# A gather pipeline with the second table 16 rows behind the first instead of 32, and four weight slots moved into row buffers

## The chip, the cores and the metric

One core of one Trainium2 chip runs the whole kernel. The metric is the device time of one execution in microseconds (us); lower is better.

## What is computed

Two blocks of a mixed model on 256 tokens of width 1024 in float32. The change acts in the last large stage, a mixture of 16,384 single-row experts. Each token scores keys, picks 128 experts (8 heads of 16), dots its input with the chosen rows of the first table `u`, and sums the chosen rows of the second table `v` with the results as weights:

```python
def peer(h, w_query, sub_keys, expert_u, expert_v):
    q = (h @ w_query).reshape(B, S, PEER_HEADS, 2, PEER_HALF)
    sc = jnp.einsum('bshcd,hckd->bshck', q, sub_keys)
    sv, si = lax.top_k(sc, PEER_TOPK)
    ...
    gate = jax.nn.softmax(top_s.astype(jnp.float32), axis=-1).astype(h.dtype)
    ...
    def one_block(args):                       # 128 tokens
        xt, et, gt = args
        u = expert_u[et]
        v = expert_v[et]
        act = jax.nn.gelu(jnp.einsum('tnd,td->tn', u, xt)) * gt
        return jnp.einsum('tn,tnd->td', act, v)
```

## The kernel before

The tokens lie in two tiles of 128 partitions. For each tile and each of its 128 picks, one indirect DMA gathers a row of 1024 floats per partition (0.524 MB), from `u` (kind 0) and from `v` (kind 1): 512 gathers in all, issued one after the other by GpSimd in the order of `GATHERS`, into 16 row buffers used in turn. A step is 32 picks (two heads): the first 32 gathers are `u` rows, after which `u` and `v` rows alternate, `v` being 32 rows behind. VectorE dots the `u` rows and also chooses the picks of the next step in three parts (`choose`); ScalarE makes a diagonal matrix of each `v` row's weights, and TensorE adds the row with it into `M`; in the last step VectorE adds every second `v` row. The query weights come as eight slots of 1.05 MB through a ring of four slots that SyncE loads, with four slots of the closing gate (`ple`) behind them; the queries of the second tile, and slots 4 to 7 of both, are computed while the first rows are gathered. Eight of the row buffers (`late`) lie in memory that holds split weights until the output product before this stage is done.

Of the kernel before, what the change touches and what calls it, by code (L numbers as in the profile page):

```python
# [39 lines left out]
GBUF = 16  # L40
EARLY_ROWS = 6
HEADS = 2
SLICE = HEADS * PK
# [38 lines left out]
def starts(table):  # L82
    out, at = {}, 0
    for name, n in table:
# [28 lines left out]
WITHIN = {("down0", 5): ("ada0e", 1)}  # L113
LATER = {unit for unit in WITHIN.values()}
AHEAD = {("ada0e", 0): ("down0", 2), ("ada1c", 0): ("b_u", 1), ("ada1f", 0): ("b_v", 2), ("ada1d", 0): ("b_out", 1),
         ("ada1e", 0): ("up1", 1)}
# [10 lines left out]
def ring_order():  # L127

    order = [(name, j) for name, j, _ in OPENING]
    for name, n in RUN:  # L130
        for i in range(n):
            if (name, i) in AHEAD:
                later, count = AHEAD[name, i]
                order += [(later, j) for j in range(count) if (later, j) not in order]
            if name != "ada0z" and (name, i) not in SIDE and (name, i) not in LATER and (name, i) != ("out", 1):
                for j in (2 * i, 2 * i + 1):
                    if (name, j) in WITHIN:
                        unit, k = WITHIN[name, j]
                        order += [(unit, 2 * k), (unit, 2 * k + 1)]
                    if (name, j) not in order:  # L140
                        order.append((name, j))
    return order
# [17 lines left out]
def signal(name, i):  # L160
# [7 lines left out]
    if name in SPLIT:  # L168
# [4 lines left out]

GATHERS = [(kind, q // SLICES, q % SLICES * SLICE + n) for step in range(STEPS + 1) for n in range(SLICE)
           for kind, q in ((0, step), (1, step - 1)) if 0 <= q < STEPS]
PLACE = {row: g for g, row in enumerate(GATHERS)}


def by_pe(row):

    kind, t, n = row
    return kind == 1 and not (t == TT - 1 and n >= NSEL - SLICE and n % 2 == 0)


READ = [sum(not by_pe(row) for row in GATHERS[:g + 1]) for g in range(len(GATHERS))]
SUMMED = [sum(by_pe(row) for row in GATHERS[:g + 1]) for g in range(len(GATHERS))]


# [36 lines left out]
def build(nc, A, out):  # L225
    with ExitStack() as ctx:
# [179 lines left out]
        rowbufs += [carve(late, 512 * k, (2, 512)) for k in range(0, 16, 2)]  # L406
        rowbufs += [carve(arena, 10240 + k, (2, 512)) for k in (0, D)]
        diags = cB
        eqc = carve(modf, 4096, (H, PK, PK))
# [65 lines left out]
        def _(sp):  # L475
            sp.dma_start(ccol, A["c"]).then_inc(sem("l_c"), 16)
            for h, (name, j) in enumerate(ORDER):
# [17 lines left out]
                if name in LONG or name in WIDE:  # L495
                    dst = dst.rearrange("p (h n) -> p h n", h=2)
                sp.dma_start(dst, slot_source(A["wpack"], name, j)).then_inc(raw_full[SLOT[h]], 16)
                if (name, j) == ("out", 1):
                    n = TURN0["conv_tok"] + 1
                    sp.wait_ge(t_free[n % 2], n // 2 + 1)  # L500
                    for i in range(2):
                        sp.dma_start(staged_raw[i].rearrange("p (h n) -> p h n", h=2),
                                     slot_source(A["wpack"], "out", 2 + i)).then_inc(sem("side_full"), 16)
# [17 lines left out]
        def _(pool):  # L521
# [66 lines left out]
            for g, row in enumerate(GATHERS):  # L588
# [6 lines left out]
                elif kind == 0 and n % SLICE == 0:  # L595
                    pool.wait_ge(sem("eidx_ready"), t * SLICES + n // SLICE + 1 + 2 * (t + n > 0))
                if g >= GBUF:
                    what, count = row_used(GATHERS[g - GBUF])
                    pool.wait_ge(sem(what), count)
                j = g % GBUF  # L600
                nc.gpsimd.indirect_dma_start(  # L601
# [6 lines left out]
        def _(act):  # L608
# [334 lines left out]
            def queries(e):  # L943
                if e < 2:
                    act.wait_ge(sem("query_made"), e + 1)
                else:
                    h = RAW["peer_q", (1, 3, 4, 5, 6, 7)[e - 2]]
                    act.wait_ge(raw_free[SLOT[h]], USE[h] + 1)
                if e < 4:
                    t, s, j = e // 2, e % 2, 2 * (e == 0)  # L950
                    dst = pqT[:, 4 * s + j:4 * s + 4, t * P:(t + 1) * P]
                    src = T[:, e % 2, j * P:]
                else:
                    dst, src = pqT[:, 2 * e:2 * e + 2, :], T[:, e % 2, :]
                nc.scalar.activation(dst, src.rearrange("p (c n) -> p c n", n=P if e < 4 else TOK),
                                     ACT.Copy).then_inc(sem("query_read"), 1)
# [16 lines left out]

            def expert_gelu(q):
                t, s = divmod(q, SLICES)
                act.wait_ge(sem("row_read"), READ[PLACE[0, t, (s + 1) * SLICE - 1]])
                n = slice(s * SLICE, (s + 1) * SLICE)
                nc.scalar.activation(actv[:, t, n], dots[:, t, n], ACT.Gelu_apprx_tanh).then_inc(sem("gelu"), 1)

            def spread(q, first=0, last=SLICE):  # L980

                t, s = divmod(q, SLICES)
                act.wait_ge(sem("weighted"), q + 1)
                for n in range(s * SLICE + first, s * SLICE + last):
# [34 lines left out]
            for e in range(STEPS):  # L1019
                queries(e)  # L1020
                if e in (0, 1):
                    sub_scores(e)
                    if e == 1:
                        expert_columns()
                elif e == 3:
                    gate_exp(0)
                elif e == 5:
                    gate_exp(1)
                elif e in (6, 7):
                    sub_scores(e - 4)  # L1030
            for q in range(SLICES, STEPS):
                if q == 6:
                    expert_gelu(0)
                sub_scores(q)
            for q in range(STEPS):
                if 0 < q < STEPS - 1:
                    gate_exp(q + 1)
                if q:
                    expert_gelu(q)
                if q == SLICES:  # L1040
                    spread(q, 0, DIAGS)
                    embed_square(0)
                    spread(q, DIAGS)
                else:
                    spread(q)
                if q == SLICES + 1:
# [6 lines left out]
        def _(pe):  # L1053
# [581 lines left out]
            def query(dst, slot, c, t=None):  # L1635

                w = raw(RAW["peer_q", slot])
                part = slice(0, TOK) if t is None else slice(t * P, (t + 1) * P)
# [42 lines left out]
            for e in range(4, STEPS):  # L1681
                bank_read(e)
                for c in range(2):
                    ins = query(T[:, e % 2, c * TOK:(c + 1) * TOK], e, c)
                release(ins, e)
                if e >= 6:
# [5 lines left out]
            def sum_row(t, n):  # L1692

                g = PLACE[1, t, n]
                k = SUMMED[g] - 1
                pe.wait_ge(sem(f"row{g % GBUF}"), 16 * (g // GBUF + 1))
                pe.wait_ge(sem("diag_made"), k + 1)
                for nb in range(2):
                    ins = nc.tensor.matmul(M[:, nb, :], diags[:, k % DIAGS, :], rowbufs[g % GBUF][:, nb, :],  # L1699
                                           start=(n == 0), stop=(n == NSEL - 1))  # L1700
# [70 lines left out]
        def _(dve):  # L1771
# [839 lines left out]
            def row_in(row):  # L2611

                g = PLACE[row]
                dve.wait_ge(sem(f"row{g % GBUF}"), 16 * (g // GBUF + 1))
                return rowbufs[g % GBUF]

# [8 lines left out]
            def expert_sum(t, n):  # L2625

                row = row_in((1, t, n))
                if n == NSEL - SLICE:
                    ins = V.tensor_scalar(T[:, :, :], row, actv[:, t, n:n + 1], None, ALU.mult)
# [5 lines left out]

            def expert_weights(q):

                t, s = divmod(q, SLICES)
                h, n = slice(s * HEADS, (s + 1) * HEADS), slice(s * SLICE, (s + 1) * SLICE)
                dve.wait_ge(sem("gate_exp"), q + 1)  # L2640
                link(V.tensor_reduce(gsum[:, h], topv[:, h, :], AX_X, ALU.add))
                link(V.reciprocal(grec[:, h], gsum[:, h]))
                link(V.tensor_tensor(gateT[:, t, n].rearrange("p (h k) -> p h k", h=HEADS), topv[:, h, :],
                                     bcast(grec[:, h], 2, PK), ALU.mult))
                dve.wait_ge(sem("gelu"), q + 1)
                V.tensor_tensor(actv[:, t, n], actv[:, t, n], gateT[:, t, n], ALU.mult).then_inc(sem("weighted"), 1)
                dve.wait_ge(sem("weighted"), q + 1)

# [56 lines left out]
            for q in range(STEPS):  # L2705
                t, s = divmod(q, SLICES)
                if q == SLICES + 1:
                    peer_done(0)
                for n in range(SLICE):
                    if n in (0, 8, 16) and q + 1 < STEPS:  # L2710
                        choose(q + 1, n // 8)
                    if (q, n) == (5, 12):
                        embed_norm(0)
                    elif (q, n) == (5, 20):
                        embed_turned(0)
                    elif (q, n) == (7, 4):
                        embed_add(0)
                    expert_dot(t, s * SLICE + n)
                expert_weights(q)
            for n in range(NSEL - SLICE, NSEL, 2):  # L2720
                expert_sum(TT - 1, n)
# [82 lines left out]
```

## Time and profile before

| | before |
|---|---|
| time, median of 3 | 1657.4 us (1655.56 to 1657.53) |
| profiled execution: time, span | 1661.04 us, 1659.2 us |
| TensorE busy | 1498.1 us (90%) |
| VectorE busy | 1051.8 us (63%) |
| GpSimd busy | 522.2 us (31%) |
| first gather issued | 961.73 us |
| HBM read | 483.39 MB |

Busy times are sums over the whole span; the gather stage fills about its last two fifths. The rate of the DMA in a stretch tells whether it is the transfers that bound that stretch: a rate that stays flat while the engines' shares change is such a sign.

### The profile page before, as it was taken

The numbers are of one execution on the slowest core, as the hardware profiler recorded it, in microseconds if no ns is written. First come the engines' busy times: TensorE is split into PE (matmuls) and PEld (weight loads), VectorE is DVE, ScalarE is ACT, GpSimd is POOL, SyncE is SP. The second block draws the span as 40 slices with busy tenths as digits, with TensorE's granted clock in tenths as the row PEclk, the third lists the DMA queues.
The fourth block names the chain that finished last, engine by engine and source line by source line (L and its number), as shares of the span: only waits on it lengthen the run. The fifth ranks groups of instructions, "written<-read, shape, count | busy, mean of one in ns | idle before, by whom it ended". The sixth has DMA issues, their size and how long they took to land.

```text
span 1659.2 us, 20640 instructions
## 1 busy us (share of the span) xinstructions
PE 1498.1 (90%) x8231; PEld 1054.1 (64%) x8231; DVE 1051.8 (63%) x1833; ACT 536.3 (32%) x757; POOL 522.2 (31%) x580
## 2 busy tenths in 40 slices
PE   5999999999999999999999998878777778987788
PEld 4977999879787999889777687322222223432234
DVE  3376655445485655453898689867676767675454
ACT  3445544344343544343413212221212121112111
POOL 3100000000000000000000045677777777777771
PEclk9999999999999999999999999999999999999999
DMA  9767656768665655564432679999999999999993
GB/s 360 268 235 287 253 182 206 260 204 316 254 220 184 244 178 194 188 220 144 144 124 79 235 287 417 419 419 419 419 420 419 419 420 419 419 419 419 419 419 161
DMA packets 116121, 485.76 MB, mean 293 GB/s; under 512 B 13520, under 2 KB 14224, under 8 KB 99648
## 3 DMA queue, kind: packets, MB, share of 16 engines
q0 software_dynamic: 78144, 281.10, 42.0%
q1 hardware_dynamic: 37888, 203.44, 33.8%
q8 instruction: 60, 0.98, 0.2%
q14 instruction: 29, 0.24, 0.0%
HBM read 483.39 MB, written 1.08 MB: 292 GB/s over the span
## 4 chain that ended last, share of the span: by engine, by line
PE 29%; POOL 13%; DMA 12%; DVE 9%; issue 5%; ACT 1%; POOLq 0%; DVEq 0%; ACTq 0%
PE G L1066 10%; PE G L1077 10%; POOL late L601 7%; DMA arena<-in_peer_u,mod 5%; POOL mod L601 3%; PE M L1699 2%; PE G L1550 2%; POOL arena L601 2%; POOL ybuf L601 2%; DMA arena<-in_peer_v,mod 2%; DMA mod<-in_peer_v,mod 2%; DMA late<-in_peer_u,mod 1%; DVE mod L2622 1%; DVE late L2622 1%; DMA late<-in_peer_v,mod 1%
## 5 line engine op out<-in xcount | busy, mean ns | idle before, releaser
L1805 DVE TENSOR_TENSOR wlo<-ring,whi 128x2048 fp32r<-128x2048 f32 x118 | 270.4, 2292 | 256.0 <-ACT whi L623 255.5
L623 ACT ACTIVATE whi<-ring 128x2048 fp32r<-128x2048 f32 x118 | 225.9, 1914 | 343.4 <-PE G L1077 187.7
L1699 PE MATMUL M<-late,cB 128*128 128x512 f32 x480 | 234.2, 614 | 50.2 <-DMA late<-in_peer_v,mod 50.1
L2622 DVE SCALAR_TENSOR_TENSOR late<-late,small,G 128x1024 f32<-128x1024 f32 x128 | 162.4, 1279 | 104.8 <-DMA late<-in_peer_u,mod 104.8
L1699 PEld LDWEIGHTS M<-late,cB 128*128 128x128 f32 x480 | 82.8, 189 | 199.6 <-DMA late<-in_peer_v,mod 134.9
L990 ACT ACTIVATE cB<-consts,mod 128x128 f32<-128x128 f32 x240 | 90.2, 398 | 361.1 <-PE M L1699 357.5
L1699 PE MATMUL M<-mod,cB 128*128 128x512 f32 x240 | 119.1, 622 | 30.3 <-DMA mod<-in_peer_v,mod 27.7
L601 POOL DMA_INDIRECT late<-in_peer_u,mod x128 | 121.8, 951 | 43.2 <-issue 34.8
L601 POOL DMA_INDIRECT late<-in_peer_v,mod x128 | 122.5, 957 | 39.1 <-issue 32.0
L555 POOL DMA_DIRECT2D gate_rows<-mod x8 | 4.6, 579 | 393.7 <-DVE mod L1903 393.7
L1699 PEld LDWEIGHTS M<-mod,cB 128*128 128x128 f32 x240 | 41.9, 192 | 104.8 <-DMA mod<-in_peer_v,mod 68.8
L1066 PE MATMUL G<-hTh,whi 128*128 128x256 f32 x720 | 103.2, 286 | 0.8 <-DVE wlo L1805 0.6
L1066 PE MATMUL G<-hTl,whi 128*128 128x256 f32 x720 | 102.6, 286 | 0.0
L1066 PE MATMUL G<-hTh,wlo 128*128 128x256 f32 x720 | 102.2, 285 | 0.0
L2622 DVE SCALAR_TENSOR_TENSOR mod<-mod,small,G 128x1024 f32<-128x1024 f32 x64 | 80.0, 1278 | 24.6 <-DMA mod<-in_peer_u,mod 24.2
L1066 PEld LDWEIGHTS G<-hTh,whi 128*128 128x128 f32 x720 | 94.0, 194 | 2.2 <-DVE wlo L1805 1.3
L1066 PEld LDWEIGHTS G<-hTl,whi 128*128 128x128 f32 x720 | 94.5, 195 | 0.0
L1066 PEld LDWEIGHTS G<-hTh,wlo 128*128 128x128 f32 x720 | 94.1, 194 | 0.0
L1077 PE MATMUL G<-whi,fh 128*128 128x512 f32 x320 | 85.9, 390 | 1.1 <-ACT mod L729 1.1
L1077 PE MATMUL G<-whi,fl 128*128 128x512 f32 x320 | 86.1, 391 | 0.3 <-DVE mod L1860 0.3
L601 POOL DMA_INDIRECT mod<-in_peer_u,mod x64 | 60.1, 939 | 56.0 <-DVE mod L2555 19.7
L1699 PE MATMUL M<-ybuf,cB 128*128 128x512 f32 x120 | 59.1, 615 | 16.3 <-DMA ybuf<-in_peer_v,mod 16.3
(448 smaller groups left out, 2464.3 us busy)
## 6 DMA issues: line engine op xcount, KB each, us to landing
ring<-in_wpack SPq DMA_DIRECT2D x180, 1024.0 KB, 5.3
mod<-in_wpack SPq DMA_DIRECT2D x8, 1024.0 KB, 8.6
late<-in_wpack SPq DMA_DIRECT2D x4, 1024.0 KB, 20.7
mod<-gate_rows POOLq DMA_DIRECT2D x8, 256.0 KB, 4.3
late<-in_peer_u,mod POOLq DMA_INDIRECT x128, 11.4
late<-in_peer_v,mod POOLq DMA_INDIRECT x128, 11.6
xs<-in_x SPq DMA_DIRECT2D x1, 1024.0 KB, 13.3
arena<-in_wsT POOLq DMA_DIRECT2D x1, 1024.0 KB, 11.1
```

The lines of the kernel that those rows point to most:

```text
L555: pool.dma_start(row_dram[u].rearrange("(j n) -> j n", j=4), rbias[0:P:32, u, :]).then_inc(sem("row_out"), 16)
L601: nc.gpsimd.indirect_dma_start(out=rowbufs[j].rearrange("p a n -> p (a n)"), out_offset=None, in_=(A["peer_u"], A["peer_v"])[kind], in_off ...
L623: nc.scalar.activation(whi[:, q % 2, :], ring[:, SLOT[raw], :], ACT.Copy).then_inc(hi_done, 1)
L990: nc.scalar.activation(diags[:, k % DIAGS, :], ident, ACT.Copy, scale=actv[:, t, n:n + 1]).then_inc(sem("diag_made"), 1)
L1066: ins = nc.tensor.matmul(dst, lhs(k), rhs(k), start=(first and k == 0), stop=(last and k == DC - 1))
L1077: ins = nc.tensor.matmul(dst, lhs(t, k0 + k), w[:, :, k, :], start=(first and n + k == 0), stop=(last and n == 2 and k == 3))
L1550: ins = nc.tensor.matmul(G[:, b % 2, t, :], xT[:, k, t * P:(t + 1) * P], w[:, k, :], start=(k == 0), stop=(k == 3))
L1699: ins = nc.tensor.matmul(M[:, nb, :], diags[:, k % DIAGS, :], rowbufs[g % GBUF][:, nb, :], start=(n == 0), stop=(n == NSEL - 1))
L1805: V.tensor_tensor(wlo[:, q % 2, :], ring[:, SLOT[raw], :], whi[:, q % 2, :].bitcast(F32), ALU.subtract).then_inc(raw_free[SLOT[raw]], 1)
L2622: V.scalar_tensor_tensor(out=row, in0=row, scalar=rstd[:, t:t + 1], in1=G[:, t, :, :], op0=ALU.mult, op1=ALU.mult, accum_out=dots[:, t, n: ...
```

## The change

The lag between the tables becomes a constant `LAG` of 16 rows, so 16 `u` rows come first and 16 `v` rows last. The gelu, the weights and the diagonals are made for half a step (16 picks) at a time, and in the last step VectorE adds 8 `v` rows instead of 16. Query weight slots 4 to 7 leave the ring and are loaded by SyncE right behind slot 3 into the memory of the eight `late` row buffers, once the third of the four halves of the output product has released its weights. Until these queries are computed, gathers use the other eight buffers only: the first 24 gathers go three times through buffers 0 to 5, 14 and 15; from the 25th on all 16 are used in turn, the `late` ones first, which wait for `late_query`. The closing of the first tile (`peer_done(0)`, `embed_*`) moves ahead by about half a step.

```diff
@@ -39,6 +39,7 @@
 HALF = 2048
 GBUF = 16
 EARLY_ROWS = 6
+LAG = 16
 HEADS = 2
 SLICE = HEADS * PK
 SLICES = H // HEADS
@@ -112,6 +113,7 @@
            ("up0", 0, 2), ("up0", 1, 3), ("ada1a", 0, 0), ("ada1a", 1, 1), ("up0", 2, 2), ("up0", 3, 3)]
 WITHIN = {("down0", 5): ("ada0e", 1)}
 LATER = {unit for unit in WITHIN.values()}
+BESIDE = [("peer_q", j) for j in range(4, 8)]
 AHEAD = {("ada0e", 0): ("down0", 2), ("ada1c", 0): ("b_u", 1), ("ada1f", 0): ("b_v", 2), ("ada1d", 0): ("b_out", 1),
          ("ada1e", 0): ("up1", 1)}
 
@@ -134,6 +136,8 @@
                 order += [(later, j) for j in range(count) if (later, j) not in order]
             if name != "ada0z" and (name, i) not in SIDE and (name, i) not in LATER and (name, i) != ("out", 1):
                 for j in (2 * i, 2 * i + 1):
+                    if (name, j) in BESIDE:
+                        continue
                     if (name, j) in WITHIN:
                         unit, k = WITHIN[name, j]
                         order += [(unit, 2 * k), (unit, 2 * k + 1)]
...
@@ -171,19 +175,25 @@
     return f"raw_free{SLOT[h]}", USE[h] + 1
 
 
-GATHERS = [(kind, q // SLICES, q % SLICES * SLICE + n) for step in range(STEPS + 1) for n in range(SLICE)
-           for kind, q in ((0, step), (1, step - 1)) if 0 <= q < STEPS]
+GATHERS = [(kind, i // NSEL, i % NSEL) for step in range(TT * NSEL + LAG)
+           for kind, i in ((0, step), (1, step - LAG)) if 0 <= i < TT * NSEL]
 PLACE = {row: g for g, row in enumerate(GATHERS)}
 
 
 def by_pe(row):
 
     kind, t, n = row
-    return kind == 1 and not (t == TT - 1 and n >= NSEL - SLICE and n % 2 == 0)
+    return kind == 1 and not (t == TT - 1 and n >= NSEL - LAG and n % 2 == 0)
 
 
 READ = [sum(not by_pe(row) for row in GATHERS[:g + 1]) for g in range(len(GATHERS))]
 SUMMED = [sum(by_pe(row) for row in GATHERS[:g + 1]) for g in range(len(GATHERS))]
+
+
+HOMES = [(0, 1, 2, 3, 4, 5, 14, 15)[g % 8] if g < 24 else (*range(6, 14), 0, 1, 2, 3, 4, 5, 14, 15)[(g - 24) % GBUF]
+         for g in range(len(GATHERS))]
+LAP = [HOMES[:g].count(HOMES[g]) for g in range(len(GATHERS))]
+GUEST = {(HOMES[g], LAP[g]): g for g in range(len(GATHERS))}
 
 
 def row_used(row):
...
@@ -495,6 +506,10 @@
                 if name in LONG or name in WIDE:
                     dst = dst.rearrange("p (h n) -> p h n", h=2)
                 sp.dma_start(dst, slot_source(A["wpack"], name, j)).then_inc(raw_full[SLOT[h]], 16)
+                if (name, j) == ("peer_q", 3):
+                    sp.wait_ge(split_used, SPLIT0["out"] + 3)
+                    for i in range(4):
+                        sp.dma_start(query_weights[:, i, :], slot_source(A["wpack"], "peer_q", 4 + i)).then_inc(sem("query_full"), 16)
                 if (name, j) == ("out", 1):
                     n = TURN0["conv_tok"] + 1
                     sp.wait_ge(t_free[n % 2], n // 2 + 1)
...
@@ -594,10 +609,12 @@
                     pool.wait_ge(sem("eidx_ready"), 2 + n // PK)
                 elif kind == 0 and n % SLICE == 0:
                     pool.wait_ge(sem("eidx_ready"), t * SLICES + n // SLICE + 1 + 2 * (t + n > 0))
-                if g >= GBUF:
-                    what, count = row_used(GATHERS[g - GBUF])
+                j = HOMES[g]
+                if LAP[g]:
+                    what, count = row_used(GATHERS[GUEST[j, LAP[g] - 1]])
                     pool.wait_ge(sem(what), count)
-                j = g % GBUF
+                elif 6 <= j < 14:
+                    pool.wait_ge(sem("late_query"), 4)
                 nc.gpsimd.indirect_dma_start(
                     out=rowbufs[j].rearrange("p a n -> p (a n)"), out_offset=None, in_=(A["peer_u"], A["peer_v"])[kind],
                     in_offset=bass.IndirectOffsetOnAxis(ap=eidx[:, t, n:n + 1], axis=0),
...
@@ -971,16 +990,16 @@
                 v = topv[:, q % SLICES * HEADS:(q % SLICES + 1) * HEADS, :]
                 nc.scalar.activation(v, v, ACT.Exp).then_inc(sem("gate_exp"), 1)
 
-            def expert_gelu(q):
+            def expert_gelu(q, part):
                 t, s = divmod(q, SLICES)
-                act.wait_ge(sem("row_read"), READ[PLACE[0, t, (s + 1) * SLICE - 1]])
-                n = slice(s * SLICE, (s + 1) * SLICE)
+                n = slice(s * SLICE + part * LAG, s * SLICE + (part + 1) * LAG)
+                act.wait_ge(sem("row_read"), READ[PLACE[0, t, n.stop - 1]])
                 nc.scalar.activation(actv[:, t, n], dots[:, t, n], ACT.Gelu_apprx_tanh).then_inc(sem("gelu"), 1)
 
-            def spread(q, first=0, last=SLICE):
+            def spread(q, first, last):
 
                 t, s = divmod(q, SLICES)
-                act.wait_ge(sem("weighted"), q + 1)
+                act.wait_ge(sem("weighted"), 2 * q + first // LAG + 1)
                 for n in range(s * SLICE + first, s * SLICE + last):
                     if not by_pe((1, t, n)):
                         continue
...
@@ -1634,7 +1653,11 @@
 
             def query(dst, slot, c, t=None):
 
-                w = raw(RAW["peer_q", slot])
+                if slot < 4:
+                    w = raw(RAW["peer_q", slot])
+                else:
+                    pe.wait_ge(sem("query_full"), 64)
+                    w = query_weights[:, slot - 4, :].rearrange("p (k n) -> p k n", k=DC)
                 part = slice(0, TOK) if t is None else slice(t * P, (t + 1) * P)
                 return product(dst, lambda k: w[:, k, c * P:(c + 1) * P], lambda k: hT[:, k, part])
 
...
@@ -1693,10 +1716,10 @@
 
                 g = PLACE[1, t, n]
                 k = SUMMED[g] - 1
-                pe.wait_ge(sem(f"row{g % GBUF}"), 16 * (g // GBUF + 1))
+                pe.wait_ge(sem(f"row{HOMES[g]}"), 16 * (LAP[g] + 1))
                 pe.wait_ge(sem("diag_made"), k + 1)
                 for nb in range(2):
-                    ins = nc.tensor.matmul(M[:, nb, :], diags[:, k % DIAGS, :], rowbufs[g % GBUF][:, nb, :],
+                    ins = nc.tensor.matmul(M[:, nb, :], diags[:, k % DIAGS, :], rowbufs[HOMES[g]][:, nb, :],
                                            start=(n == 0), stop=(n == NSEL - 1))
                     if (t, n, nb) == (TT - 1, NSEL - 1, 0):
                         ins.then_inc(sem("row_summed"), 1)
...
@@ -2633,18 +2656,20 @@
                                                  op0=ALU.mult, op1=ALU.add)
                 ins.then_inc(sem("row_read"), 1)
 
-            def expert_weights(q):
+            def expert_weights(q, part):
 
                 t, s = divmod(q, SLICES)
                 h, n = slice(s * HEADS, (s + 1) * HEADS), slice(s * SLICE, (s + 1) * SLICE)
-                dve.wait_ge(sem("gate_exp"), q + 1)
-                link(V.tensor_reduce(gsum[:, h], topv[:, h, :], AX_X, ALU.add))
-                link(V.reciprocal(grec[:, h], gsum[:, h]))
-                link(V.tensor_tensor(gateT[:, t, n].rearrange("p (h k) -> p h k", h=HEADS), topv[:, h, :],
-                                     bcast(grec[:, h], 2, PK), ALU.mult))
-                dve.wait_ge(sem("gelu"), q + 1)
+                if part == 0:
+                    dve.wait_ge(sem("gate_exp"), q + 1)
+                    link(V.tensor_reduce(gsum[:, h], topv[:, h, :], AX_X, ALU.add))
+                    link(V.reciprocal(grec[:, h], gsum[:, h]))
+                    link(V.tensor_tensor(gateT[:, t, n].rearrange("p (h k) -> p h k", h=HEADS), topv[:, h, :],
+                                         bcast(grec[:, h], 2, PK), ALU.mult))
+                n = slice(s * SLICE + part * LAG, s * SLICE + (part + 1) * LAG)
+                dve.wait_ge(sem("gelu"), 2 * q + part + 1)
                 V.tensor_tensor(actv[:, t, n], actv[:, t, n], gateT[:, t, n], ALU.mult).then_inc(sem("weighted"), 1)
-                dve.wait_ge(sem("weighted"), q + 1)
+                dve.wait_ge(sem("weighted"), 2 * q + part + 1)
 
             def peer_done(t):
 
...
@@ -2704,20 +2729,22 @@
             first_heads()
             for q in range(STEPS):
                 t, s = divmod(q, SLICES)
-                if q == SLICES + 1:
-                    peer_done(0)
                 for n in range(SLICE):
                     if n in (0, 8, 16) and q + 1 < STEPS:
                         choose(q + 1, n // 8)
-                    if (q, n) == (5, 12):
+                    if n == LAG:
+                        expert_weights(q, 0)
+                    if (q, n) == (4, 18):
+                        peer_done(0)
+                    elif (q, n) == (4, 28):
                         embed_norm(0)
-                    elif (q, n) == (5, 20):
+                    elif (q, n) == (5, 4):
                         embed_turned(0)
-                    elif (q, n) == (7, 4):
+                    elif (q, n) == (6, 20):
                         embed_add(0)
                     expert_dot(t, s * SLICE + n)
-                expert_weights(q)
-            for n in range(NSEL - SLICE, NSEL, 2):
+                expert_weights(q, 1)
+            for n in range(NSEL - LAG, NSEL, 2):
                 expert_sum(TT - 1, n)
             peer_done(1)
             last_turned()
```

The rest of the diff replaces the buffer number `g % GBUF` by `HOMES[g]` and the lap by `LAP[g]` where buffers are waited for, lets ScalarE and TensorE signal and wait for `late_query`, and bounds VectorE's share of the last `v` rows by `LAG`.

## Rows read from the trace of the kernel before

**Rows 1.** Stretches: busy us per engine (PE PEld DVE ACT POOL), clock, DMA share, GB/s.

```profile
962.00:1028.50 66.50, 63.30 (x414) 58.66 (x413) 62.53 (x180) 11.86 (x26) 37.92 (x41) 0.97 0.98 385
1028.50:1600.00 571.50, 461.66 (x1015) 174.56 (x1013) 390.46 (x875) 113.97 (x268) 428.75 (x454) 0.99 1.03 419
...
1632.00:1659.00 27.00, 21.72 (x85) 14.95 (x84) 11.03 (x17) 5.90 (x9) 0.00 (x0) 1.00 0.09 34
```

**Rows 2.** Timeline of PE: start us, us, engine, line, operation, count, idle before.

```profile
961.44 1.07 PE L1077 MATMUL G<-wlo,hTh 128*128 128x512 f32 x4
...
981.82 36.91 PE L1066 MATMUL T<-hT,ring 128*128 128x128 f32 x224 [1.82 <-ACT hT L931]
...
1019.45 7.07 PE L1066 MATMUL T<-hT,ring 128*128 128x256 f32 x32
```

**Rows 3.** Timeline of DVE: the first and the sixteenth dot.

```profile
987.74 1.28 DVE L2622 SCALAR_TENSOR_TENSOR mod<-mod,small,G 128x1024 f32<-128x1024 f32 x1
...
1010.61 1.27 DVE L2622 SCALAR_TENSOR_TENSOR arena<-arena,small,G 128x1024 f32<-128x1024 f32 x1
```

More of the change, by code:

```diff
@@ L407, in build @@
         rowbufs += [carve(arena, 10240 + k, (2, 512)) for k in (0, D)]
+        query_weights = carve(late, 0, (4, HALF))
         diags = cB
@@ L945, in queries @@
                     act.wait_ge(sem("query_made"), e + 1)
-                else:
-                    h = RAW["peer_q", (1, 3, 4, 5, 6, 7)[e - 2]]
-                    act.wait_ge(raw_free[SLOT[h]], USE[h] + 1)
+                elif e < 4:
+                    h = RAW["peer_q", 2 * e - 3]
+                    act.wait_ge(raw_free[SLOT[h]], USE[h] + 1)
+                else:
+                    act.wait_ge(sem("late_query"), e - 3)
                 if e < 4:
@@ L1026, in _ @@
                     gate_exp(0)
-                elif e == 5:
-                    gate_exp(1)
                 elif e in (6, 7):
                     sub_scores(e - 4)
+            expert_gelu(0, 0)
+            gate_exp(1)
             for q in range(SLICES, STEPS):
-                if q == 6:
-                    expert_gelu(0)
                 sub_scores(q)
             for q in range(STEPS):
+                if q:
+                    expert_gelu(q, 0)
                 if 0 < q < STEPS - 1:
                     gate_exp(q + 1)
-                if q:
-                    expert_gelu(q)
                 if q == SLICES:
@@ L1042, in _ @@
                     embed_square(0)
-                    spread(q, DIAGS)
+                    spread(q, DIAGS, LAG)
                 else:
-                    spread(q)
+                    spread(q, 0, LAG)
+                expert_gelu(q, 1)
+                spread(q, LAG, SLICE)
                 if q == SLICES + 1:
@@ L1684, in _ @@
                     ins = query(T[:, e % 2, c * TOK:(c + 1) * TOK], e, c)
-                release(ins, e)
+                ins.then_inc(sem("late_query"), 1)
                 if e >= 6:
@@ L2613, in row_in @@
                 g = PLACE[row]
-                dve.wait_ge(sem(f"row{g % GBUF}"), 16 * (g // GBUF + 1))
-                return rowbufs[g % GBUF]
+                dve.wait_ge(sem(f"row{HOMES[g]}"), 16 * (LAP[g] + 1))
+                return rowbufs[HOMES[g]]
             def expert_dot(t, n):
@@ L2627, in expert_sum @@
                 row = row_in((1, t, n))
-                if n == NSEL - SLICE:
+                if n == NSEL - LAG:
                     ins = V.tensor_scalar(T[:, :, :], row, actv[:, t, n:n + 1], None, ALU.mult)
```

## Prediction

> From the first gathered row to shortly before the end the kernel is bound by its transfers: 385 GB/s from 962 to 1028.5 us, then a flat 419 until 1600, and 27 us of other work behind them [rows 1]. So 1 MB that is not moved in time costs 2.4 us, and steady-state waits of the engines cost nothing while the queue holds rows.
>
> No byte is removed. The four query slots (1.05 MB each) can't use the idle stretch before 962 us, because their memory is read by the output product until about 962.5 us [rows 2]; they merely start with the first rows instead of some 20 us later.
>
> What is lost: until all queries are done, gathers may use eight buffers only, and stop after 24 rows. PE runs the queries without a break from 981.8 to 1018.7 us and the last one from 1019.5 to 1026.5 [rows 2], so the late buffers open at about 1026.5, and their data flow 2 us later. Rows 8 to 23 are let in by the sixteen dots from 987.7 to 1011.9 us [rows 3], so all are issued by 1013 and landed near 1018, and the transfers then stand idle. By 1028.5 us, before moved 66.5 x 0.385 = 25.6 MB; after can move 24 rows (12.6 MB), eight weight slots (8.4) and the projection (1.05), 22.0 MB. The missing 3.6 MB cost 8.6 us at 419 GB/s, and nothing later makes that up, since the rate is already flat. A wait at the first value rows may add 1 us; a fuller queue at the start gives about 1 back. The shorter lag leaves the tail alone: the last row still lands last, and the same sum, gate and store follow it.
>
> The strongest way to faster: if the queries finish some 10 us earlier because their weights lie ready, the gap closes, and with the fuller start and a shorter last batch the time is 1653 us.
>
> I predict 1666 us, with 1657 to 1671 as the range; faster by over 0.2% 0.14, within 0.2% 0.17, slower 0.69.

## The result and the profile after

The kernel became slower by about 20 us.

| | before | after |
|---|---|---|
| time, median | 1657.5 us (1655.6 to 1659.7, 4 runs) | 1678.5 us (1673.0 to 1680.8, 4 runs) |
| ratio, 95% interval | | 1.0116 [1.0096, 1.0135] |
| profiled execution: time, span | 1661.0 us, 1659.2 us | 1673.0 us, 1671.1 us |
| first gather issued | 961.73 us | 956.05 us |
| last row sum of VectorE starts | 1636.61 us | 1648.54 us |
| between the two: the gather stage | 674.9 us | 692.5 us |
| from there to the end | 22.6 us | 22.6 us |

The profiled executions differ by 11.9 us of span only, because in this execution the stage began 5.7 us earlier. The starts of VectorE's splits in the two traces drift apart by 5.7 us in small steps between 64 and 770 us, in code that the diff leaves alone. The stage itself is 17.6 us longer, and the tail behind it is the same to a tenth. So the stage is what has to be explained; all traces below are read from their own first gather.

Stretches of the kernel after; columns as in the rows of before.

```profile
956.05:1056.05 100.00, 91.38 (x497) 74.03 (x496) 68.83 (x192) 24.71 (x50) 44.76 (x48) 0.93 0.83 321
...
1060.00:1637.00 577.00, 468.04 (x1004) 181.72 (x1002) 388.33 (x871) 108.33 (x273) 435.40 (x462) 0.97 1.03 419
...
1010.00:1020.00 10.00, 10.00 (x52) 8.91 (x51) 3.31 (x10) 1.28 (x2) 0.00 (x0) 1.00 0.44 177
1020.00:1030.00 10.00, 5.93 (x40) 4.95 (x40) 4.91 (x8) 5.56 (x8) 6.73 (x8) 0.93 0.67 226
1030.00:1040.00 10.00, 7.97 (x21) 4.83 (x21) 6.34 (x12) 4.11 (x11) 2.38 (x3) 0.56 0.62 246
1040.00:1050.00 10.00, 10.00 (x24) 4.37 (x23) 1.78 (x3) 2.41 (x6) 7.56 (x9) 1.00 0.83 279
```

The first 100 us of the stage in the kernel before:

```profile
961.73:1061.73 100.00, 90.60 (x496) 72.95 (x494) 95.12 (x271) 22.94 (x50) 59.86 (x64) 0.95 0.99 395
```

The whole loss lies in those first 100 us: 39.5 MB moved before, 32.1 MB after, and 7.4 MB at 419 GB/s are 17.7 us of the 17.6. Behind them the rate is flat at 419 in both, as in [rows 1], so nothing is lost or won back later. The Trainium skill (HBM Reference, Specifications) says that a core which streams alone reaches about 425 GB/s, bounded by its DMA engines; the 419 of both traces agrees with a stage held at that bound. The 177 to 279 GB/s between 1010 and 1050 us are a stage that is short of gathers.

GpSimd's gathers of the kernel after, the first and those that it had to wait for (timeline: start, us, line, operation, idle before and its releaser):

```profile
956.05 1.02 POOL L618 DMA_INDIRECT mod<-in_peer_u,mod  x1 [19.75 <-DVE mod L2578]
...
984.07 0.94 POOL L618 DMA_INDIRECT mod<-in_peer_u,mod  x1 [17.30 <-DVE mod L2645]
...
1021.13 0.93 POOL L618 DMA_INDIRECT late<-in_peer_u,mod  x1 [12.05 <-PE T L1085]
...
1031.06 0.94 POOL L618 DMA_INDIRECT mod<-in_peer_u,mod  x1 [0.30 <-issue]
1039.31 0.94 POOL L618 DMA_INDIRECT mod<-in_peer_v,mod  x1 [7.32 <-PE M L1722]
1040.55 0.94 POOL L618 DMA_INDIRECT mod<-in_peer_u,mod  x1 [0.30 <-issue]
```

These are the 1st, 9th, 25th, 33rd, 34th and 35th gather. The 25th waits 12 us for the queries (line 1085 is their product), as forecast. The 34th waits 7.3 us more, for line 1722: TensorE's sum of a value row. Its counterparts before, which went out 18.6 us earlier in that trace and 24.3 us earlier counted from the first gather (58.9 us behind it, not 83.3):

```profile
1019.43 0.94 POOL L601 DMA_INDIRECT mod<-in_peer_u,mod  x1 [6.04 <-DVE mod L2622]
1020.67 0.94 POOL L601 DMA_INDIRECT mod<-in_peer_v,mod  x1 [0.30 <-issue]
...
1045.09 0.94 POOL L601 DMA_INDIRECT mod<-in_peer_v,mod  x1 [0.30 <-issue]
```

The last of them is the 50th gather, 83.4 us behind the first. TensorE's timeline after, which answers to [rows 2]:

```profile
976.15 16.19 PE L1085 MATMUL T<-hT,ring 128*128 128x128 f32 x128 [1.83 <-ACT hT L948]
992.17 20.89 PE L1085 MATMUL T<-hT,late 128*128 128x256 f32 x96
...
1013.79 7.07 PE L1085 MATMUL T<-hT,late 128*128 128x256 f32 x32
...
1032.13 2.04 PE L1638 MATMUL M<-arena 128*128 128x128 f32 x8 [0.87 <-ACT late L985]
1035.34 5.42 PE L1722 MATMUL M<-mod,cB 128*128 128x512 f32 x8 [1.16 <-ACT cB L1009]
```

Its queries are as long as before and as late behind the first gather; the first sum of a value row starts at 1035.34, 79.3 us behind the first gather, as in the kernel before (1040.88, 79.2 us behind). TensorE's order of work is the same. What moved is the value rows: the first is now the 18th gather, not the 34th, and sits in its buffer until TensorE gets to it. VectorE, which answers to [rows 3], shows a third wait:

```profile
1013.35 0.19 DVE L2667 TENSOR_TENSOR mod<-mod,small 128x32 f32<-128x32 f32 x1
1025.06 0.17 DVE L2671 TENSOR_TENSOR mod<-mod 128x16 f32<-128x16 f32 x1 [11.51 <-ACT mod L997]
```

The new weights of half a step stand in the middle of VectorE's dots and wait for ScalarE's first gelu (line 997), which stands behind the copy of the eighth query and the scores after it in ScalarE's program. So three waits are new, and each of them could be the one that counts.

### The profile page after: what moved, and what is told of

Its sections match the earlier page's. It is cut to its first block, busy times and chain, and to the rows that moved or that the text cites. A ratio compares the mean times of both kernels' runs of the same rounds, so it can differ in the third digit from the quotient of the medians.

```text
span 1671.1 us, 20740 instructions
## 1 busy us (share of the span) xinstructions
PE 1509.2 (90%) x8263; PEld 1065.1 (64%) x8263; DVE 1044.5 (63%) x1833; ACT 539.3 (32%) x776; POOL 521.6 (31%) x580
## 4 chain that ended last, share of the span: by engine, by line
PE 34%; POOL 14%; DMA 9%; issue 6%; DVE 5%; ACT 2%; POOLq 0%; ACTq 0%; DVEq 0%
PE G L1085 10%; PE G L1096 9%; POOL late L618 8%; PE M L1722 4%; DMA late<-in_peer_u,mod 4%; POOL mod L618 4%; PE T L1085 3%; POOL arena L618 2%; PE G L1569 2%; POOL ybuf L618 2%; DMA ybuf<-in_peer_v,mod 1%; DMA late<-in_peer_v,mod 1%; DMA mod<-in_peer_v,mod 1%; DVE late L2645 1%; DVE wlo L1828 1%
## 5 line engine op out<-in xcount | busy, mean ns | idle before, releaser
L2645 DVE SCALAR_TENSOR_TENSOR late<-late,small,G 128x1024 f32<-128x1024 f32 x120 | 153.4, 1280 | 129.8 <-DMA late<-in_peer_u,mod 129.7
L1722 PEld LDWEIGHTS M<-late,cB 128*128 128x128 f32 x496 | 87.8, 189 | 183.0 <-DMA late<-in_peer_v,mod 103.5
L1722 PE MATMUL M<-mod,cB 128*128 128x512 f32 x248 | 133.4, 673 | 53.1 <-ACT cB L1009 25.0
L1722 PEld LDWEIGHTS M<-mod,cB 128*128 128x128 f32 x248 | 49.0, 212 | 134.3 <-issue 74.8
L618 POOL DMA_INDIRECT late<-in_peer_u,mod x120 | 114.5, 954 | 48.4 <-issue 32.6
L2645 DVE SCALAR_TENSOR_TENSOR mod<-mod,small,G 128x1024 f32<-128x1024 f32 x68 | 85.2, 1279 | 32.8 <-DMA mod<-in_peer_u,mod 31.9
L618 POOL DMA_INDIRECT mod<-in_peer_u,mod x68 | 63.8, 939 | 61.8 <-DVE mod L2645 22.2
L997 ACT ACTIVATE mod<-mod 128x16 f32<-128x16 f32 x16 | 3.4, 216 | 231.5 <-DVE late L2645 231.4
```

The costliest lines, as they stand in the source:

```text
L618: nc.gpsimd.indirect_dma_start(out=rowbufs[j].rearrange("p a n -> p (a n)"), out_offset=None, in_=(A["peer_u"], A["peer_v"])[kind], in_off ...
L2645: V.scalar_tensor_tensor(out=row, in0=row, scalar=rstd[:, t:t + 1], in1=G[:, t, :, :], op0=ALU.mult, op1=ALU.mult, accum_out=dots[:, t, n: ...
```

## The experiments

All times beside runs of the kernel before on the same chip, where it took 1658.6 us (medians of 9 and of 13 runs; 1657.5 us beside the changed kernel). "Ratio" is the time over that of the kernel before. "25th", "34th" and "50th" are the issue of that gather behind the first, "stage" runs from the first gather to VectorE's last row sum; both from the trace.

| kernel | median us | ratio, 95% interval | 25th | 34th | 50th | stage |
|---|---|---|---|---|---|---|
| before | 1658.6 | | 42.0 | 58.9 | 83.4 | 674.9 |
| after | 1678.5 | 1.0116 [1.0096, 1.0135] | 65.1 | 83.3 | 103.1 | 692.5 |
| lag alone | 1675.3 | 1.0104 [1.0080, 1.0129] | 42.0 | 83.3 | 103.2 | 692.9 |
| query slots alone | 1668.3 | 1.0055 [1.0034, 1.0077] | 65.1 | 76.2 | 96.1 | 686.3 |
| after, late buffers opened in pairs | 1675.3 | 1.0106 [1.0081, 1.0132] | 52.8 | 81.7 | 101.6 | 690.9 |
| lag alone, first value row held back | 1670.8 | 1.0057 [1.0026, 1.0088] | 42.0 | 72.5 | 96.6 | 685.2 |
| the same, first gelu early | 1658.0 | 0.9999 [0.9982, 1.0017] | 42.0 | 59.8 | 84.9 | 675.0 |
| lag alone, first gelu early | 1672.4 | 1.0084 [1.0059, 1.0109] | 42.0 | 81.3 | 101.2 | 690.9 |

Main theory: the first value row holds its buffer until TensorE's first sum, and so the 34th gather. Rival: the gate on the late buffers.

### The lag alone

```diff
-BESIDE = [("peer_q", j) for j in range(4, 8)]
+BESIDE = []
...
+HOMES = [g % GBUF for g in range(len(GATHERS))]
...
-                elif 6 <= j < 14:
-                    pool.wait_ge(sem("late_query"), 4)
```

(and the four slots load, are waited for and are released through the ring, as before the change)

> The lag of 16 and the half-step weights stay; the query weights go through the ring again and all 16 row buffers are open from the start, so no gather waits for the queries. Theory of the first value row: the 18th gather is now a value row, its buffer is wanted again by the 34th gather, and TensorE adds it only when all queries and scores are done, at about 1045 us on the clock of the kernel before. Up to 1047 us only 33 rows (17.3 MB), eight slots (8.4) and the projection (1.05), 26.7 MB, can move, against 25.6 + 18.5 x 0.419 = 33.4 MB before: 16 us are lost, about 1673 us, and GpSimd waits over 15 us before the 34th gather for TensorE's first sum. Theory of the gate on the late buffers: with the gate gone the loss is gone, 1657 us within 3.

Measured: 1675.3 us, the stage 692.9 us, as long as that of the whole change. GpSimd's 25th, 33rd and 34th gather:

```profile
1000.06 0.94 POOL L610 DMA_INDIRECT late<-in_peer_u,mod  x1 [4.17 <-DVE late L2631]
...
1028.81 0.94 POOL L610 DMA_INDIRECT mod<-in_peer_u,mod  x1 [19.09 <-DVE mod L2631]
1041.32 0.94 POOL L610 DMA_INDIRECT mod<-in_peer_v,mod  x1 [11.57 <-PE M L1708]
```

With every buffer open the 25th gather goes out as before, 23 us earlier than in the change, and nothing is won: the 34th goes out at 83.3 us in both. The gate is not needed for the loss. But the 33rd waited 19 us for VectorE, which neither theory had: that is VectorE's stop for the first gelu (12.7 us in this trace), and it had to be told apart from TensorE's sum.

### The query slots alone

The kernel before with the lag of 32 and weights for whole steps:

```diff
+HOMES = [(0, 1, 2, 3, 4, 5, 14, 15)[g % 8] if g < 24 else (*range(6, 14), 0, 1, 2, 3, 4, 5, 14, 15)[(g - 24) % GBUF]
...
+                elif 6 <= j < 14:
+                    pool.wait_ge(sem("late_query"), 4)
```

(with the loads behind slot 3 and the signals of the change)

> The kernel before with its lag of 32 and whole-step weights; only the last four query slots go into the late row buffers, and gathers use the other eight until the queries are done. Theory of the first value row: the first value row is the 34th gather and pins nothing until the 50th, so only the gate costs, 25.6 - 22.0 = 3.6 MB or 8.6 us at 419 GB/s: about 1665 us, and the gate's cost is not additive with the lag's. Theory of the gate: this part holds the whole loss, 1672 us or more.

Measured: 1668.3 us, 9.1 us more by the ratio (0.0055 x 1658.6; 5.6 to 12.8 by its interval), and 11.4 us more of stage. GpSimd's 24th, 25th, 33rd and 34th gather:

```profile
1010.71 0.94 POOL L617 DMA_INDIRECT arena<-in_peer_u,mod  x1 [0.30 <-issue]
1024.05 0.94 POOL L617 DMA_INDIRECT late<-in_peer_u,mod  x1 [12.41 <-DVE arena L2644]
...
1033.98 0.94 POOL L617 DMA_INDIRECT mod<-in_peer_u,mod  x1 [0.30 <-issue]
1035.22 0.93 POOL L617 DMA_INDIRECT mod<-in_peer_v,mod  x1 [0.31 <-issue]
```

The gate stops the gathers for 12.4 us (the releaser named is VectorE, but the 16th dot was done at 1010.0; it is the eighth query, whose product ends at 1016.71 + 7.07 = 1023.8 us). No second stop follows, for the value rows are 32 behind. In the first 66.5 us this kernel and the changed one move at 332 GB/s, 22.1 MB, where the forecast had 22.0. By itself the gate costs about what the forecast had said, and together with the lag next to nothing: 17.6 us in the stage for both against 18.0 for the lag alone.

### The change with the late buffers opened in pairs

```diff
-                    pool.wait_ge(sem("late_query"), 4)
+                    pool.wait_ge(sem("late_query"), (j - 6) // 2 + 1)
```

> The changed kernel, but each pair of late buffers opens as soon as the query whose slot lies in it is done, not after all four; the pairs free themselves every 7 us from about 999 us on, so the 12 us wait of the 25th gather is nearly gone. Theory of the first value row: the 34th gather still waits for TensorE's first sum, at the same moment as in the changed kernel, so that the wait moves from the 25th to the 34th gather (7.3 us to some 15) and the time stays that of the changed kernel within 3 us. Theory of the gate: 8 to 12 us come back, about 1667 us.

Measured: 1675.3 us; stage 690.9 us against 692.5. GpSimd's 25th, 31st, 33rd and 34th gather:

```profile
1009.35 0.94 POOL L618 DMA_INDIRECT late<-in_peer_u,mod  x1 [0.30 <-issue]
...
1020.01 0.94 POOL L618 DMA_INDIRECT late<-in_peer_u,mod  x1 [3.07 <-PE T L1085]
...
1025.70 0.94 POOL L618 DMA_INDIRECT mod<-in_peer_u,mod  x1 [3.51 <-DVE mod L2645]
1038.23 0.94 POOL L618 DMA_INDIRECT mod<-in_peer_v,mod  x1 [11.59 <-PE M L1722]
```

The 12 us wait is gone from the 25th gather, and most of it turns up again at the 34th (11.6 us where it was 7.3): the gate was hidden under the value row. The first 66.5 us move at 385 GB/s again, as in the kernel before, and still the stage loses 16.0 us. The 1.6 us that came back are no more than TensorE's first sum coming 1.6 us earlier in this trace (77.7 us behind the first gather, not 79.3).

### The lag alone, with the first value row held back

From the 33rd `u` row on, two `v` rows go with each `u` row until the lag is 16; ScalarE also makes the second gelu ahead of the first diagonals:

```diff
+FIRST_LAG = 32
+GATHERS, BEHIND = [], 0
+for step in range(TT * NSEL + LAG):
+    if step < TT * NSEL:
+        GATHERS.append((0, step // NSEL, step % NSEL))
+    while BEHIND < min(2 * (step - FIRST_LAG + 1), step - LAG + 1):
+        GATHERS.append((1, BEHIND // NSEL, BEHIND % NSEL))
+        BEHIND += 1
```

> As the kernel with the lag alone, but the first value row is held back to 32 rows behind; from there two value rows go with each row of the first table until the lag is 16, and it stays 16 to the end. ScalarE makes the second gelu of the first step ahead of the diagonals of that step. Theory of the first value row: the first value row is again the 34th gather and pins nothing before the 50th, so the loss of the lag alone is gone, 1657 us within 3, although the lag is 16 for the other nine tenths of the stage and at the end. If the lag of 16 itself costs (weights too late for the value rows), it stays near the kernel with the lag alone, 1670 us or more.

Measured: 1670.8 us. The expectation failed: the stage is 7.7 us shorter than with the lag alone, but still 10.3 us longer than before. GpSimd's 33rd and 34th gather, then what VectorE and TensorE waited for:

```profile
1032.55 0.94 POOL L616 DMA_INDIRECT mod<-in_peer_u,mod  x1 [19.62 <-DVE mod L2640]
1033.79 0.93 POOL L616 DMA_INDIRECT mod<-in_peer_v,mod  x1 [0.30 <-issue]
```

```profile
1030.27 0.17 DVE L2666 TENSOR_TENSOR mod<-mod 128x16 f32<-128x16 f32 x1 [12.76 <-ACT mod L993]
...
1050.48 5.46 PE L1717 MATMUL M<-mod,cB 128*128 128x512 f32 x8 [11.09 <-ACT cB L1005]
```

The 34th gather no longer waits for TensorE; the 33rd waits for VectorE, which stood 12.8 us for the first gelu. The order of ScalarE in this kernel (second gelu first) handed that stop on to TensorE's first sum, which starts at 1050.48, 89.2 us behind the first gather. What remained was thus either VectorE's stop or a lasting cost of the lag, which the next run tells apart.

### The same with the first gelu early

```diff
                 elif e == 3:
                     gate_exp(0)
+                elif e == 5:
+                    expert_gelu(0, 0)
...
-            expert_gelu(0, 0)
```

> As the kernel with the lag of 16 whose first value row is held back to 32, but ScalarE makes the first gelu behind its sixth query copy (about 1012 us), not behind the eighth and the scores (1030 us). In the run without this, VectorE stood for 12.8 us before the first half-step weights and the 33rd gather waited 19.6 us. Theory that this stop is what was left of the loss: VectorE goes on at once, the 33rd gather waits some 6 us as before the change, and the time is that of the kernel before, 1658 us within 3. If the lag of 16 costs in the steady stretch, the time stays about 1668 us.

Measured: 1658.0 us, ratio 0.9999 [0.9982, 1.0017]; stage 675.0 us against 674.9. The first 100 us, then the 33rd and 34th gather:

```profile
957.81:1057.81 100.00, 91.38 (x499) 73.18 (x498) 87.06 (x249) 26.14 (x54) 58.68 (x63) 0.95 0.99 395
```

```profile
1016.38 0.94 POOL L616 DMA_INDIRECT mod<-in_peer_u,mod  x1 [6.89 <-DVE mod L2641]
1017.62 0.94 POOL L616 DMA_INDIRECT mod<-in_peer_v,mod  x1 [0.30 <-issue]
```

The rate is back at 395 GB/s. A lag of 16 rows in the rest of the stage and at its end costs nothing and brings nothing, within the 3 us either way of the interval.

### The lag alone with the first gelu early

The same edit to the first gelu, on the kernel with the lag alone.

> As the kernel with the lag of 16 alone, with the same early gelu: VectorE's stop of some 12 us is gone, the value rows come as early as in the change. Theory of the first value row: the 33rd gather goes out 10 us earlier, but the 34th still waits for TensorE's first sum, which comes at most 3 us earlier; the time stays at 1672 to 1676 us. Theory that VectorE's stop is the main cost of the lag: 8 us or more come back, about 1665 us.

Measured: 1672.4 us, stage 690.9 us. GpSimd's 33rd and 34th gather:

```profile
1019.21 0.94 POOL L610 DMA_INDIRECT mod<-in_peer_u,mod  x1 [6.39 <-DVE mod L2632]
1042.44 0.93 POOL L610 DMA_INDIRECT mod<-in_peer_v,mod  x1 [22.29 <-PE M L1709]
```

VectorE's stop is gone, the 33rd gather goes out as before the change, and the 34th then waits 22.3 us for TensorE. Only 2 us of the 18 come back, as much as TensorE's first sum comes earlier. This run isolates the cause: with the gate and VectorE's stop both away, the early value row alone costs 16 us of stage (13.9 us by the ratio, 9.8 to 18.1). In all four kernels whose first value row is the 18th gather, the 34th goes out 4.0 us after TensorE's first sum starts: 83.3, 83.3, 81.7 and 81.3 us after sums at 79.3, 79.3, 77.7 and 77.3 us (the change, lag alone, pairs, and this one).

## Why the prediction was right in direction and wrong in size

The forecast was 1666 us (1657 to 1671); the kernel took 1678.5 us.

**The main cause.** With the lag of 16 the first row of the second table is the 18th gather instead of the 34th. TensorE adds rows only after all its queries and scores; its first sum starts 79 us after the first gather in the kernel before and in the changed one. Until then that row holds its buffer, and as the gathers are issued in one fixed order, the 34th gather, which wants this buffer, stops all that follow it. It went out 83.3 us after the first, not 58.9 us; the 50th gather, 103.1 us after it instead of 83.4. So when that buffer came free, 33 gathers were out where the kernel before had 49: 16 fewer, 16 x 1.25 = 20 us of transfers, of which the gather stage, from the first gather to VectorE's last row sum, lost 17.6 us. With the lag of 16 alone (no gate on the buffers), and ScalarE's first gelu early enough that no other new wait is left, the kernel still took 1672.4 us, with a 22.3 us wait at this gather and 16.0 us more of stage. With the first value row held back to its old place as well, and the lag 16 afterwards, it took 1658.0 us against 1658.6 before.

**Right: the transfers bound the stage, and lost time does not come back.** The rate behind the first 100 us was 419 GB/s before and after, and 7.4 MB that were not moved in those 100 us cost 17.7 us by that rate; the stage grew by 17.6 us. GpSimd issues gathers there nearly without a wait too, one every 1.24 us, so its issue is a rival bound. It is not the one that holds: the time from issue to landing grows through the stage (`u` rows into the late buffers: from 9.3 to 14.7 us before, from 7.5 to 12.0 us after), so the transfers are the slower of the two, by about 1%.

**Right: moving the weight slots wins nothing.** They start 0.8 us after the first gather (956.86 us against 956.05 us in the trace after), so no idle stretch is filled.

**Right by itself, but not the cost of this change: the gate on the late buffers.** Gathers may use eight buffers only until the queries are done. The forecast gave this 8.6 us, from 22.0 MB moved in the first 66.5 us instead of 25.6; the changed kernel moved 22.1. With the query slots moved alone, and the lag left at 32, the kernel took 1668.3 us, 9.1 us more by the ratio (11.4 us of stage). In the changed kernel the gate shows as a wait of 12.0 us, yet it ends before the value row's does and lies wholly under it: opening the late buffers one pair at a time took the wait away, brought the first 66.5 us back to 25.6 MB, and left 1675.3 us.

**The step that failed: "a wait at the first value rows may add 1 us".** It was the term that set the size: measured by itself it is 16.0 us of stage, and with the gate the two make 17.6 us, not 8.6 + 1. The sum counted what lets the first 24 rows in, and took the gathers behind the gate as free. The trace of before had the number that was needed: TensorE's first row sum at 1040.88 us, 79.2 us after the first gather. Put against the buffer that the 34th gather wants, it says that 33 rows can be out until that buffer is free, 83 us after the first gather, where before 49 were.

**Not borne out: "a fuller queue at the start gives about 1 back".** The start was fuller: 7.5 MB in the first 20 us against 6.6 before. By 30 us the lead was gone (10.6 MB against 10.5), because the ninth gather then waited 17.3 us for VectorE's first dot to free one of the eight buffers.

**Right: the tail is not touched.** From VectorE's last row sum to the end it is 22.6 us in both traces.

**The rival did not come.** The way to faster was that the queries, with their weights lying ready, finish 10 us earlier. They end 64.8 us after the first gather in both traces (1026.5 - 961.7, 1020.9 - 956.1): TensorE had never waited for their weights.

**Not seen at all: VectorE's stop.** The weights for half a step stand between the 16th and the 17th dot, and waited 11.5 us for a gelu that ScalarE's program has behind the eighth query's copy. In the changed kernel this lies under the other two waits. It shows once the gate is gone and the first value row is held back: with the lag of 16 and these two the kernel took 1670.8 us, and with the gelu earlier as well 1658.0 us.

What stays open: the medians differ by some 20 us, the stages of the profiled executions by 17.6 us, with an interval of 16 to 22 us on the former; the few us between them are not explained by any run.

## What to carry to other kernels

Where transfers are issued in one fixed order through a few shared buffers, a transfer that comes sooner than its reader can take it is not early but in the way: look up when the reader's first instruction runs, and count how many transfers may be out by then. Waits that overlap don't add up, so remove them one at a time and together before a cost is given to one: here waits of 12 us (the gate), 12 us (VectorE's stop) and 7 us (the value row) made 17.6 us of stage together, but the value row alone made 16.0, the gate alone 11.4 and VectorE's stop without the other two 10.3, and taking the gate's wait away beside the others gave back 1.6. The wait that looked shortest was the one that counted. When work is cut into smaller pieces, check the first piece's place in every engine's program, since a piece that is asked for earlier waits behind whatever its engine has ahead of it.

## What the runs showed of the hardware

GpSimd issues one gather of 128 rows of 4 KB every 1.24 us (1039.31, 1040.55 us), and the transfers drain one every 1.25 us (0.524 MB at 419 GB/s). Issue is thus hardly ahead and refills a queue slowly: for `u` rows into the late buffers the median time from issue to landing grew from 9.3 us (1080 to 1130 us) to 14.7 us (1560 to 1600 us) before, and from 7.5 to 12.0 us after. Over the whole stage the medians by buffer are 10.6 to 11.8 us before and 8.6 to 9.2 us after, and the rate was 419 GB/s with either depth. This stage ran as fast with the shorter queue as with the longer one; what the short one lacks is the cushion for the next stop.

TensorE's granted clock fell to a mean of 0.56 from 1030 to 1040 us after, so it was at the lower of its levels (1.2 GHz) for most of that stretch, behind 10 us in which TensorE was busy for 5.9 us. The first two row sums (eight instructions) took 5.4 us, at a mean granted clock of 0.66, and four later ones (16 instructions, from 1044.03 us) 7.0 us at 1.00. Before the change the first two took 5.45 us, also at 0.66, so this lengthens the hold on the buffers in both kernels and is not part of the difference.
